# Entering the second layer of a two-layer backbone tile by tile

**Profiler page.** One profiled execution on the slowest core, in us unless ns is written; L12 is line 12 of the kernel. 1 busy time (PEld: TensorE's weight loads), 2 busy tenths in 40 slices (PEclk: granted clock), 3 DMA queues, 4 the chain that ended last, 5 costly groups with the idle time before them and its releaser, 6 DMA issues.

```text
span 1722.6 us, 17085 instructions
## 1 busy us (share of the span) xinstructions
PE 1396.9 (81%) x6192; PEld 604.5 (35%) x6192; DVE 353.1 (21%) x825; ACT 325.3 (19%) x614; POOL 350.4 (20%) x438
## 2 busy tenths in 40 slices
PE   3999978999888888787775299698888887888783
PEld 0433346545333332222222145454333332322231
DVE  1101456245101000000000502744300000000001
ACT  2101277311011111111110303541111111111111
POOL 2405145000211111111110234420112111111111
PEclk9999999998999999999998599898999999999996
DMA  9688720156899999999999200207899999999992
GB/s 328 250 309 327 267 98 3 49 220 264 313 419 419 419 419 420 420 421 420 420 420 344 110 0 0 98 26 319 342 418 418 418 420 420 419 419 420 419 377 89
DMA packets 96467, 521.20 MB, mean 303 GB/s; under 512 B 15452, under 2 KB 25944, under 8 KB 40352
## 3 DMA queue, kind: packets, MB, share of 16 engines
q1 hardware_dynamic: 80240, 500.19, 71.5%
q0 software_dynamic: 11984, 17.20, 3.0%
q10 hardware_dynamic: 4192, 3.11, 0.6%
HBM read 520.88 MB, written 21.30 MB: 315 GB/s over the span
## 4 chain that ended last, share of the span: by engine, by line
PE 48%; DMA 27%; SPq 9%; DVE 7%; ACT 6%; issue 2%; POOL 1%; ACTq 0%; POOLq 0%; DVEq 0%
DMA wt<-in_expert_w_up 15%; PE ps L827 15%; DMA ar<-in_expert_w_up 6%; PE ps L839 6%; SPq L383 6%; PE ps L560 6%; PE ps L557 5%; PE ps L743 5%; SPq L387 3%; DMA wt<-in_ada_w 3%; PE ps L511 2%; DMA ar<-in_expert_w_down 2%; PE ps L623 2%; PE ps L635 1%; ACT ar L1120 1%
## 5 line engine op out<-in xcount | busy, mean ns | idle before, releaser
L827 PE MATMUL ps<-wt,ar 128*64 128x512 f32 x1408 | 322.9, 612 | 40.9 <-DMA wt<-in_expert_w_up 39.5
L1594 DVE TENSOR_TENSOR ar<-ar,ps 64x256 f32<-64x256 f32 x65 | 27.5, 423 | 851.0 <-ACT ar L1120 851.0
L827 PEld LDWEIGHTS ps<-wt,ar 128*64 128x64 f32 x1408 | 110.1, 141 | 249.3 <-issue 220.3
L839 PE MATMUL ps<-wt,ar 128*64 128x512 f32 x704 | 172.5, 635 | 26.1 <-DVE ar L1598 26.1
L827 PE MATMUL ps<-ar 128*64 128x512 f32 x672 | 154.1, 612 | 31.9 <-DMA ar<-in_expert_w_up 24.4
L1771 POOL COPY idsc<-ids 128x1 uint32 (+1 forms) x64 | 11.8, 184 | 694.6 <-ACT ar L1117 694.6
L1120 ACT ACTIVATE ar<-ps 64x512 f32<-64x512 f32 x65 | 38.3, 589 | 505.2 <-PE ps L827 505.2
L560 PE MATMUL ps<-ar,wt 128*128 128x512 f32 (+1 forms) x320 | 119.5, 531 | 2.4 <-DVE ar L1225 2.4
L1117 ACT ACTIVATE ar<-ps 128x512 f32<-128x512 f32 x65 | 38.8, 597 | 353.6 <-PE ps L839 353.6
L827 PEld LDWEIGHTS ps<-ar 128*64 128x64 f32 x672 | 52.6, 141 | 132.0 <-issue 116.0
L557 PE MATMUL ps<-wt,ar 128*128 128x512 f32 x224 | 97.8, 594 | 0.0
(11 more groups left out here) (276 smaller groups left out, 1334.1 us busy)
## 6 DMA issues: line engine op xcount, KB each, us to landing
wt<-in_expert_w_gate SPq DMA_DIRECT2D x44, 2048.0 KB, 27.8
wt<-in_expert_w_up SPq DMA_DIRECT2D x44, 2048.0 KB, 34.2
wt<-in_expert_w_down SPq DMA_DIRECT2D x44, 2048.0 KB, 33.8
wt<-in_ada_w SPq DMA_DIRECT2D x42, 1024.0 KB, 6.9
ar<-in_expert_w_gate SPq DMA_DIRECT2D x21, 2048.0 KB, 28.8
ar<-in_expert_w_up SPq DMA_DIRECT2D x21, 2048.0 KB, 33.9
ar<-in_expert_w_down SPq DMA_DIRECT2D x21, 2048.0 KB, 33.9
wt<-in_w_in SPq DMA_DIRECT2D x10, 1024.0 KB, 15.8
```

Source lines behind the costliest of these rows:

```text
L827: ins = mm(ps[64 * u:64 * u + 64, q, :], hs[:, q, k % 4, 64 * (k // 4):64 * (k // 4) + 64], w[:, u * 4096 + k * 512:u * 4096 + (k + 1) * 5 ...
L839: ins = mm(ps[64 * u:64 * u + 64, 4 + q, :], hidT[:, 2 * (j % 2) + j // 2, :], w[:, j * D + u * 512:j * D + (u + 1) * 512], start=(j == 0) ...
```

**Old kernel.**

- time before, median of 3 runs: 1726.18 us (1722.63 to 1727.4)
- profiled execution: its time, its span: 1724.41 us, 1722.6 us
- TensorE matmul busy: 1396.9 us, 81% of the span
- VectorE, ScalarE, GpSimd busy: 353.1, 325.3, 350.4 us
- chain that ended last: TensorE 48%, DMA 27%, SyncE's issue 9%, VectorE 7%, ScalarE 6%
- mean DMA rate: 303 GB/s

**Task.**

```python
for l in range(DEPTH):
    ctx_out = l < DEPTH - 1
    h  = modulate(x, norm1_g[l], sh1, sc1)          # rms_norm(x) * (1 + scale) + shift
    hc = modulate(ctx, norm1_g[l], csh1, csc1)
    mix, mixc = token_mixers(h @ w_in[l], hc @ w_in[l], ...)   # u | q | k | v | hq, hi, zf, zb, gate
    x = x + g1 * (mix @ w_out[l])
    h2 = modulate(x, norm2_g[l], sh2, sc2)
    if ctx_out:
        ctx = ctx + cg1 * (mixc @ w_out[l])
        h2c = modulate(ctx, norm2_g[l], csh2, csc2)
        y = hier_moe(concat([h2, h2c]), ...)        # two experts of each token, weighted
        x, ctx = x + g2 * y[latent], ctx + cg2 * y[context]
    else:
        x = x + g2 * hier_moe(h2, ...)
return x
```

**Change tried.** In layer 1 the order of groups becomes keys, values and queries first, then `u`, then the rest; the weights are loaded in that order. VectorE does the residual addition itself, in both layers' ends. Each tile gets its own factor and is normed, transposed into two of PSUM banks 4 to 7, and moved to `hT` by ScalarE alone in eight pieces. TensorE transposes tile 0, and then tiles 1, 2 and 3 just ahead of the matmuls of `kvh` 1, `kvh` 2 and `q` 2; each `kvh` group waits for its own tile's evacuation. VectorE combines tiles 0 and 1 before norming tile 0, then alternates. On GpSimd, in layer 1, the squares of queries and keys go ahead of the pooling sums. Layer 0's entry stays as it is.

```diff
@@ group order @@
-    out = [("u", 0, "a"), ("u", 1, "a")]
+    pool = [("u", 0, "a"), ("u", 1, "a")]
+    out = pool if l == 0 else []
     for t in range(NT):
         out.append(("kvh", t, "v"))
         if l == 0 or t >= 2:
             out.append(("q", t, "v"))
+    if l:
+        out += pool
@@ SyncE: loads of layer 1's projection weights @@
-                    for i in range(6):
+                    for i in (1, 2, 0, 3, 4, 5):
                         load_win(1, i)
@@ TensorE @@
+            def tile_T(t):
+
+                pe.wait_ge(s_xn.h, s_xn.at(1, t + 1))
+                if t >= 2:
+                    pe.wait_ge(s_tra.h, s_tra.at(1, t - 1))
+                for k in range(KT):
+                    ins = nc.tensor.transpose(ps[:, 4 + 2 * (t % 2) + k // 4, (k % 4) * P:(k % 4 + 1) * P], tok[:, t, k * P:(k + 1) * P], ident)
+                ins.then_inc(s_tr.h, 1)
...
-                norm_T(l)
-                pe.wait_ge(s_trv.h, s_trv.at(l, KT // 2))
-                pe.wait_ge(s_tra.h, s_tra.at(l, KT // 2))
+                if l == 0:
+                    norm_T()
+                    pe.wait_ge(s_trv.h, s_trv.at(l, KT // 2))
+                    pe.wait_ge(s_tra.h, s_tra.at(l, KT // 2))
+                else:
+                    tile_T(0)
...
                     pe.wait_ge(s_win[gi], (l + 1) * 16 * len(WIN[gi][3]))
+                    if l and (name, i) in (("kvh", 1), ("kvh", 2), ("q", 2)):
+                        tile_T(i if name == "kvh" else 3)
+                    if l and name == "kvh":
+                        pe.wait_ge(s_tra.h, s_tra.at(1, i + 1))
@@ ScalarE @@
             def square(l, t):
                 if l == 1:
                     act.wait_ge(s_x2.h, s_x2.at(0, t + 1))
+                    A(yb[t][:, 1], x[:, t, :], ACT.Square, accum_out=ss[:, t:t + 1]).then_inc(s_ss.h, 1)
+                    act.wait_ge(s_var.h, s_var.at(1, t + 1))
+                    A(rs[:, t:t + 1], ss[:, t:t + 1], ACT.Sqrt).then_inc(s_sq.h, 1)
+                    return
...
+            def tile_out(t):
+
+                if t == 0:
+                    act.wait_ge(s_mod.h, s_mod.at(1, 1))
+                act.wait_ge(s_tr.h, s_tr.at(1, t + 1))
+                for k in range(KT):
+                    ins = A(hT[:, k, t * P:(t + 1) * P], ps[:, 4 + 2 * (t % 2) + k // 4, (k % 4) * P:(k % 4 + 1) * P], ACT.Identity,
+                            scale=A1[:, 1, k, t // 2:t // 2 + 1], bias=mod[:, 1, 0, k, t // 2:t // 2 + 1])
+                ins.then_inc(s_tra.h, 1)
...
-                if l:
-                    norm_in(l)
-                norm_out(l)
+                if l == 0:
+                    norm_out(l)
...
-                for n, t in enumerate(QTL[l]):
+                def scaled(n):
+
                     act.wait_ge(s_yl[n], 16 * (l + 1))
-                    A(yb[n][:, 0], yb[n][:, 0], ACT.Copy, scale=gw[:, t, 0:1]).then_inc(s_c0.h, 1)
-                    if l == 0 and n:
-                        square(1, n - 1)
+                    A(yb[n][:, 0], yb[n][:, 0], ACT.Copy, scale=gw[:, QTL[l][n], 0:1]).then_inc(s_c0.h, 1)
+
+                scaled(0)
+                scaled(1)
+                if l == 0:
+                    for t in range(NT):
+                        square(1, t)
+                        if t + 2 < NT:
+                            scaled(t + 2)
+                        tile_out(t)
@@ VectorE @@
-                for n, t in enumerate(QTL[l]):
+                def combine(n):
+
+                    t = QTL[l][n]
+                    y0, y1 = yb[n][:, 0], yb[n][:, 1]
                     v.wait_ge(s_yl[n], 16 * (l + 1))
-                    y0, y1 = yb[n][:, 0], yb[n][:, 1]
                     v.wait_ge(s_c0.h, s_c0.at(l, n + 1))
                     link(V.scalar_tensor_tensor(out=y0, in0=y1, scalar=gw[:, t, 1:2], in1=y0, op0=ALU.mult, op1=ALU.add))
-                    V.tensor_tensor(y0, y0, row[3][t // 2], ALU.mult).then_inc(s_c1.h, 1)
+                    link(V.tensor_tensor(y0, y0, row[3][t // 2], ALU.mult))
+                    V.tensor_tensor(x[:, t, :], x[:, t, :], y0, ALU.add).then_inc(s_x2.h, 1)
+
+                def tile_norm(t):
+
+                    v.wait_ge(s_ss.h, s_ss.at(1, t + 1))
+                    V.tensor_scalar(ss[:, t:t + 1], ss[:, t:t + 1], 1.0 / D, EPS, ALU.mult, ALU.add).then_inc(s_var.h, 1)
+                    v.wait_ge(s_sq.h, s_sq.at(1, t + 1))
+                    link(V.reciprocal(rs[:, t:t + 1], rs[:, t:t + 1]))
+                    V.tensor_scalar(tok[:, t, :], x[:, t, :], rs[:, t:t + 1], None, ALU.mult).then_inc(s_xn.h, 1)
+
+                combine(0)
+                combine(1)
+                if l == 0:
+                    tile_norm(0)
+                    combine(2)
+                    tile_norm(1)
+                    combine(3)
+                    tile_norm(2)
+                    tile_norm(3)
@@ GpSimd (the bodies of pooling() and squares() are the old ones) @@
+                if l == 0:
+                    pooling()
+                    squares()
+                else:
+                    squares()
+                    pooling()
...
-                for n, t in enumerate(QTL[l]):
-                    g.wait_ge(s_c1.h, s_c1.at(l, n + 1))
-                    G.tensor_tensor(x[:, t, :], x[:, t, :], yb[n][:, 0], ALU.add).then_inc(s_x2.h, 1)
```

More of the change, by code:

```diff
@@ L316, in backbone @@
         s_c0 = layered("s_c0", 4)
-        s_c1 = layered("s_c1", 4)
         s_x2 = layered("s_x2", 4)
@@ L522, in ada_T, with norm_T @@
                 ins.then_inc(s_adc, 1)
-            def norm_T(l):
+            def tile_T(t):
[5 more added lines that the diff above has]
+                ins.then_inc(s_tr.h, 1)
+            def norm_T():
+                l = 0
                 pe.wait_ge(s_xn.h, s_xn.at(l, NT))
@@ L1671, in _ @@
                 G.memset(up, 0.0).then_inc(s_up0, 1)
[L1673 to L1703, removed]
+                def pooling():
+                    g.wait_ge(s_ipa.h, s_ipa.at(l, 2))
+                    N = 4 * PADL
+                    link(G.tensor_tensor(w2[:, 0:N - 1], up[:, 0:N - 1], up[:, 1:N], ALU.add))
+                    link(G.tensor_tensor(w4[:, 0:N - 3], w2[:, 0:N - 3], w2[:, 2:N - 1], ALU.add))
+                    g.wait_ge(s_lw if l else s_lwp, 16 * 12)
+                    U4 = up.rearrange("p (i s t) -> p i s t", i=2, s=2)
+                    dst = pooled[:].rearrange("p i (s t) -> p i s t", s=2)
+                    def group(gi, src, w):
+                        r, i = 64 * (gi % 2), gi // 2
+                        a = 8 - (w - 1) // 2
+                        s = src.rearrange("p (i s t) -> p i s t", i=2, s=2)[r:r + 64, i, l:2, a:a + 256]
+                        ic = icnt[r:r + 64, i, :].unsqueeze(1).to_broadcast([64, 2 - l, 256])
+                        link(G.tensor_tensor(dst[r:r + 64, i, l:2], s, ic, ALU.mult))
+                        return G.tensor_tensor(dst[r:r + 64, i, l:2], dst[r:r + 64, i, l:2], U4[r:r + 64, i, l:2, 8:264], ALU.subtract)
+                    link(group(0, w2, 2))
+                    link(group(1, w4, 4))
+                    link(G.tensor_tensor(w2[:, 0:N - 7], w4[:, 0:N - 7], w4[:, 4:N - 3], ALU.add))
+                    link(group(2, w2, 8))
+                    link(G.tensor_tensor(w4[:, 0:N - 15], w2[:, 0:N - 15], w2[:, 8:N - 7], ALU.add))
+                    group(3, w4, 16).then_inc(s_pl.h, 1)
+                    g.wait_ge(s_pl.h, s_pl.at(l, 1))
@@ new lines, in squares @@
+                def squares():
+                    for t in range(NT):
+                        h0 = 0 if l == 0 or t >= 2 else 8
+                        nv = sum(1 for name, i, e in in_groups(l) if e == "v" and i <= t)
+                        g.wait_ge(s_ipv.h, s_ipv.at(l, nv))
+                        if t:
+                            g.wait_ge(s_qss.h, s_qss.at(l, t))
+                        qk = tok[:, t, 0:640].rearrange("p (h d) -> p h d", h=10)
+                        G.tensor_tensor(qtmp[:, h0:], qk[:, h0:], qk[:, h0:], ALU.mult).then_inc(s_qsq.h, 1)
```

**Effect.** The edit hardly moved the run time (-0.39%).

The changed kernel takes 1718.01 us, the median of 20 runs (1714.04 to 1734.27), beside 1725.73 us for the kernel before (20 runs). The ratio is 0.9961 with a 95% interval of 0.9943 to 0.998: 6.7 us faster, between 3.4 and 9.8. The profiled execution took 1715.14 us; its span is 1713.2 us.

The account below looks back on a forecast made before the run. The prediction took a serial chain between layer 0's last expert and layer 1's projection, then TensorE back to back to the forget gates, as the bound; 5.5 - 1 + 2 = 6.5 us saved gave 1719.5 us, range 1714 to 1726.

Parts of the forecast that it names:

- the end: End of layer 1: with the last addition off GpSimd and VectorE no longer slowed, about 2 us saved.
- the tile-by-tile entry: Entry of layer 1: TensorE starts on tile 0 alone, so the gates end about 5.5 us earlier, less 1 us.
- contention: Layer 1's gates: pooling behind the squares moves GpSimd's rotation against VectorE's gate work, 1 us taken off the gain.
- The start of TensorE: Layer 1's projection: first matmul at about 970.3 instead of 987.55, 17.3 us earlier.
- What is given back between the matmuls: Layer 1's projection: transposes 4 us at most, two evacuation waits 5.8 us, cold first group 2 us.
- Three sets of transposes: Tiles 1 to 3, between projection matmuls: 24 transposes at most 0.17 us each, 4 us at most.
- two waits for an evacuation: Layer 1's projection: TensorE twice waits for a whole evacuation, about 2.9 us each, 5.8 us.
- the cold first group of projection matmuls: Start of layer 1's projection: 2 us allowed for a first group at a cold clock.
- the rival: Layer 1's three interrupted groups: clock stays low, 18.6 us beyond the allowance, about 1738 us; slower given 0.07.
- That the entry's gain would reach the end: From layer 1's gates to the program's end: the 5.5 us, less 1 us, counted whole in the 6.5 us total.

**Why the prediction's total held and parts of it did not.**

The main cause of the measured gain is the end of the program: moving the last layer's residual addition from GpSimd to VectorE shortened the stretch from ScalarE's last expert copy to the end from 26.4 to 21.8 us, 4.6 of the 6.7 us (3.4 to 9.8) by which the kernel is faster; in the traces compared, layer 1 up to that copy gave 0.1 us, and the rest lies within the interval. With everything else of the change kept and only that addition back on GpSimd, the kernel took 1721.61 us, a ratio to before of 1.0007 (0.9985 to 1.0028). The total, 1719.5 us forecast and 1718.01 measured, came out by luck: the prediction gave the end 2 us and the tile-by-tile entry 4.5 (5.5 less 1 for contention), the traces show 4.6 and 0.1, and two errors of opposite sign largely cancelled.

- **The size of the end, missed.** The prediction gave it 2 us, for a shorter chain of operations. That chain did shrink by 1.85 us. What it left out, and what gave the other 2.7 us, is that GpSimd closes its program with an instruction called DRAIN that ends 5.6 us after its last operation; with the last addition on GpSimd this DRAIN, not the store of the output, ended the program, 2.7 us after the store was seen complete. One operation of 0.19 us, put on GpSimd behind the last addition and needed by nobody, brought the time to 1721.65 us (ratio 0.9987) and moved the end from 3.05 to 6.05 us after the last addition. The Trainium skill, "VectorE: DVE Perf Modes", section "The DRAIN you can't avoid", speaks of DRAINs at the start and end of a program as about 12 ns, on all five engines. SyncE's closing one here took 13 ns and TensorE's 8 ns, but GpSimd's 5.54 us on the idle engine, and the measurement decides.
- **The start of TensorE, right.** Layer 1's first projection matmul was forecast 17.3 us earlier, and came 17.9 us earlier.
- **What is given back between the matmuls, nearly right.** Three sets of transposes took 1.04 us each (4 us at most forecast for all), two waits for an evacuation 2.99 us each (2.9), the cold first group of projection matmuls 2.4 us more than the second, which had the full clock (2 forecast). Not in the sum: after the second wait the granted clock fell again to an average of 0.66 over 5 us, and the third group took 8.7 us instead of 7.0. Of the rival, a clock low through all three groups at 18.6 us (18.7 by its own figures), only these 1.7 us came. The gates were through 4.6 us earlier, 5.5 forecast.
- **Contention, right in kind, too small.** The pooling sums now run ahead of GpSimd's rotation of queries and keys, which so falls on VectorE's work on the forget gates. Three of VectorE's operations took 1.05 to 1.64 us instead of about 0.5, and the logarithms came 2.7 us late; 1 us was allowed. With the rotation of one tile left out the operations had their old lengths and the 2.7 us were back. The Trainium skill, "GPSIMD Engine Reference", section "8. Key points", says that GpSimd shares its interfaces to SBUF with VectorE and contends with VectorE's instructions that have two inputs there or run in a two-port mode. For two inputs the trace agrees, with 3.25 us for a multiplication of two tensors beside GpSimd and 1.22 without; the slowed gate operations have one input, and their mode is not in the trace.
- **That the entry's gain would reach the end, wrong.** The 2.0 us left at the logarithms were gone at the first product of attention with the values: TensorE had the lower level of its clock, 1.2 GHz, for 13.4 us after the first scores, before the change for 8.1 us. Three groups of matmuls that begin 8.9 us after the first scores took 2.08, 2.08 and 1.36 us for it, where each took 1.16 before; that is the whole 2.0 us. All four kernels with the tile-by-tile entry show the longer stretch (56.5 to 56.8 us from the logarithm to that product), the two with the old entry don't (54.8 us both). What makes the clock return later wasn't isolated. It isn't the contention alone, as nearly all of it stayed when that was taken away.
- **What the prediction never priced by itself.** The addition on VectorE also ends the combination at layer 0's end sooner: with it moved in both layers and all tiles entering layer 1 together as before, TensorE's first matmul came 3.8 us earlier. That kernel took 1714.04 us, a ratio of 0.9943 (0.9923 to 0.9963), and it kept its 3.8 us at the products of attention with the values, where the whole change had none. So the tile-by-tile entry spends all of its own head start and those 3.8 us as well. By the one trace of each, the kernel with the additions alone is ahead of the whole change by 3.9 us at those products; the times can't tell the two apart.

**What to carry to other kernels.**

Price each part of a compound change by itself against the old order of everything else; here the moved additions alone were worth at least about as much as the whole change (ratios 0.9943 and 0.9961), and the head start of 17.9 us at one engine was worth nothing 157 us later. When an order changes, look at which of VectorE's and GpSimd's operations now fall beside each other, not only at who waits for whom. And see which engine finishes last: a program that ends on GpSimd paid 5.6 us after its last operation here, and ended 2.7 us after SyncE had seen the output stored.

**What was not expected of the hardware.**

GpSimd's closing DRAIN took 5.54 us on an idle engine, and ended 5.55 us after an operation of 0.19 us and 5.57 us after one of 2.33 us. Moved to VectorE, an addition that took GpSimd 2.33 us with VectorE idle took 1.22 us, and it also freed its neighbour, a multiplication that had been stretched from 1.22 to 3.25 us.
